# Second x tile queued on SyncE, ScalarE's table and decay rates moved out of the first tile's chain, in a hybrid decoder layer on eight cores

### What does this kernel compute?

```
D_MODEL, BATCH, SEQ, D_FF = 2048, 4, 2048, 8192
def reference(x, norm_mix_w, w_in, ..., norm_final_w):
    h = x
    h = h + hybrid_mixer(rmsnorm(h, norm_mix_w), w_in, ..., w_out)
    h = h + squared_relu_mlp(rmsnorm(h, norm_mlp_w), w_up, w_down)
    return rmsnorm(h, norm_final_w)

# inside hybrid_mixer
q, k, v, g, z, xbc, dt = jnp.split(jnp.einsum('bsd,df->bsf', h, w_in), ...)
xbc = silu(causal_depthwise_conv(xbc, conv_w, conv_b))
a = -jnp.exp(a_log)                       # decay rates, one per head
y_ssd = ssd_chunked(xs, softplus(dt + dt_bias), a, bm, cm) + d_skip * xs
y_ret = retention_chunkwise(rope(q), rope(k), v)
return jnp.einsum('bsf,fd->bsd', concat([norm(y_ret) * silu(g), norm(y_ssd * silu(z))]), w_out)
```

### Which lines change?

SyncE loads x tile 1 behind tile 0 and the constants; GpSimd no longer does, and on odd cores issues the third weight before tiles 5 and 6. ScalarE loads its table by a one-element exponential ahead of its list, and the exponential of the decay rates follows the first `norm`; VectorE negates them after its own first `norm`. The lists of all engines are laid anew. Of these the diff shows the head of the odd cores' lists and the odd cores' ScalarE and VectorE lists around the last blocks.

```diff
 ORDER = {
...
     1: {
         "tensor": """
-            T.0.0@0 T.0.1@1 v0.0@2 T.1.0@3 T.1.1@4 T.2.0@5 T.2.1@6 v0.1@7 v0.2@0 conv.P.b0.0@1 T.3.0@2 T.3.1@3 T.4.0@4
-            T.4.1@5 T.5.0@6 T.5.1@7 pv.1.0@0 v0.3@1 v0.4@2 v0.5@3 conv.P.b0.1@4 pv.1.1@5 T.6.0@6 T.6.1@7 conv.P.x00.0@1
+            T.0.0@0 T.0.1@1 v0.0@2 T.1.0@3 T.1.1@4 v0.1@5 T.2.0@6 T.2.1@7 v0.2@0 conv.P.b0.0@1 T.3.0@2 T.3.1@3 T.4.0@4
+            T.4.1@5 pv.1.0@6 v0.3@7 v0.4@0 pv.1.1@2 T.5.0@3 T.5.1@4 T.6.0@5 T.6.1@1 v0.5@7 conv.P.b0.1@0 v0.6@6
...
         "scalar": """
-            norm.0 v0.0 norm.1 norm.2 norm.3 v0.1 norm.4 v0.2 conv.P.b0.0 norm.5 silu.P.b0.0 norm.6 v0.3 pv.1.0 v0.4 v0.5
+            norm.0 norm.1 v0.0 norm.2 v0.1 norm.3 norm.4 v0.2 conv.P.b0.0 norm.5 v0.3 norm.6 v0.4 pv.1.0 pv.1.1
...
-            sq3.10.1 sq3.11.1 sq3.12.1 sq3.13.1 sq3.14.1 sq3.15.1 root3.1 sq3.8.2 sq3.9.2 sq3.10.2 sq3.11.2 sq3.12.2
+            sq3.10.1 sq3.11.1 sq3.12.1 sq3.13.1 sq3.14.1 sq3.15.1 sq3.8.2 sq3.9.2 root3.1 sq3.10.2 sq3.11.2 sq3.12.2
...
         "vector": """
-            norm.0 T.0.0 T.0.1 v0.0 norm.1 T.1.0 norm.2 T.1.1 T.2.0 T.2.1 v0.1 norm.3 v0.2 norm.4 conv.P.b0.0 T.3.0 norm.5
+            norm.0 T.0.0 T.0.1 norm.1 v0.0 T.1.0 T.1.1 norm.2 v0.1 T.2.0 T.2.1 norm.3 v0.2 norm.4 T.3.0 T.3.1 T.4.0 T.4.1
...
-            dn.3.13.1 ad3.12.1 ad3.13.1 dn.3.14.1 ad3.14.1 dn.3.15.1 ad3.15.1 out.0.1 out.1.1 out.2.1 out.3.1 out.4.1
-            out.5.1 out.6.1 out.7.1 out.8.1 out.9.1 out.10.1 out.11.1 out.12.1 out.13.1 out.14.1 out.15.1 dn.3.8.2
-            dn.3.9.2 dn.3.10.2 ad3.8.2 dn.3.11.2 ad3.9.2 dn.3.12.2 ad3.10.2 dn.3.13.2 ad3.11.2 dn.3.14.2 ad3.12.2
+            dn.3.13.1 ad3.12.1 ad3.13.1 dn.3.14.1 ad3.14.1 dn.3.15.1 ad3.15.1 dn.3.8.2 ad3.8.2 dn.3.9.2 ad3.9.2 out.0.1
+            out.1.1 out.2.1 out.3.1 out.4.1 out.5.1 out.6.1 out.7.1 out.8.1 out.9.1 out.10.1 out.11.1 out.12.1 out.13.1
+            dn.3.10.2 out.14.1 out.15.1 dn.3.11.2 dn.3.12.2 ad3.10.2 dn.3.13.2 ad3.11.2 dn.3.14.2 ad3.12.2 dn.3.15.2
...
@@ scalar_program, norm @@
             a.activation(out=SS[0:r, i, 2:3], in_=SS[0:r, i, 1:2], func=AF.Exp, scale=-0.5).then_inc(rstd, 1)
+            if i == 0:
+                a.activation(out=abc, in_=abc, func=AF.Exp).then_inc(abc_exp, 1)
@@ scalar_program, ahead of the list @@
-        w.wait_ge(cst_in, 16)
-        a.activation(out=abc, in_=abc, func=AF.Exp).then_inc(abc_exp, 1)
+        w.wait_ge(clear_ok, 1)
+        a.activation(out=NWT[:, 31, 3:4], in_=SS[:, 63, 3:4], func=AF.Exp)
@@ vector_program, norm @@
             v.tensor_scalar(out=xb[i % 2][0:k], in0=xst[i][0:k], scalar1=r, scalar2=None, op0=ALU.mult).then_inc(xb_scaled, 1)
+            if i == 0:
+                w.wait_ge(abc_exp, 1)
+                v.tensor_scalar(out=abc, in0=abc, scalar1=-1.0, scalar2=None, op0=ALU.mult).then_inc(abc_ok, 1)
@@ vector_program, ahead of the list @@
-        w.wait_ge(abc_exp, 1)
-        v.tensor_scalar(out=abc, in0=abc, scalar1=-1.0, scalar2=None, op0=ALU.mult).then_inc(abc_ok, 1)
@@ gpsimd_program @@
         weight(0)
-        load_x(1)
         load_x(2)
         weight(1)
         load_x(3)
         load_x(4)
+        weight(2)
+        load_x(5)
+        load_x(6)
         if P:
-            load_x(5)
-            weight(2)
-            load_x(6)
             weight(3)
...
         else:
-            weight(2)
-            load_x(5)
-            load_x(6)
@@ sync_program @@
         q.dma_start(out=xst[0], in_=io["x"][0:128, :]).then_inc(x_in[0], 16)
         q.dma_start(out=CST[:, 0:C_SMALL], in_=io["cst"][:, 0:C_SMALL]).then_inc(cst_in, 16)
+        q.dma_start(out=xst[1], in_=io["x"][128:256, :]).then_inc(x_in[1], 16)
```

More of the change, by code:

```diff
@@ L40 @@
[L40 to L44, removed]
@@ L120 @@
[L120 to L123 removed]
+            T.0.0@0 T.0.1@1 v0.0@2 T.1.0@3 T.1.1@4 v0.1@5 T.2.0@6 T.2.1@7 v0.2@0 conv.S.0.0@1 conv.S.0.1@2 T.3.0@3 T.3.1@4
@@ new lines @@
+            ro.14.k.1@7 yy.13.4 vg.13.5@1 ktr.14@5 mt.6.1@4 ro.14.q.0@0 yy.13.5@3 st.13.5@6 ro.14.q.1@7 vg.14.6@1
+            vg.14.7@5 sc.14.6@2 sc.14.7@4 st.14.6@6 sc.14.8@3 ro.15.k.0@0 yy.14.6@7 yy.14.7 st.14.7@1 ro.15.k.1@2
+            vg.14.8@4 mt.7.1@5 ro.15.q.0@6 yy.14.8@3 ktr.15@1 ro.15.q.1@7 ro.16.k.0@0 ro.16.k.1@2 sc.15.0@4 sc.15.1@5
+            sc.15.2@1 mt.8.1@3 ro.16.q.0@6 vg.15.0@7 ktr.16@0 vg.15.1@2 yy.15.0@4 st.15.0@5 vg.15.2@3 yy.15.1 st.15.1@7
+            ro.16.q.1@0 yy.15.2@1 st.15.2@2 vg.16.3@5 sc.16.3@3 sc.16.4@7 sc.16.5@0 vg.16.4@6 yy.16.3@2 st.16.3@5
@@ new lines @@
+            op.11.0@5 op.12.0@4 op.13.0@2 op.14.0@6 op.15.0@0 op.8.1@1 ms2.0@7 op.9.1@3 op.10.1@5 op.11.1@4 op.12.1@2
+            op.13.1@6 op.14.1@0 op.15.1@1 op.8.2@7 ms2.1@3 op.9.2@5 op.10.2@4 op.11.2@2 op.12.2@6 op.13.2@0 op.14.2@1
+            op.15.2@7 up.0.0.0.0@3 up.0.0.1.0@5 ms2.2@4 up.0.0.0.1@2 up.0.0.1.1@6 up.0.1.0.0@0 up.0.1.1.0@1 up.0.1.0.1@7
+            up.0.1.1.1@3 up.0.0.0.2@5 up.0.0.1.2@4 up.0.1.0.2@2 up.0.1.1.2@6 up.0.2.0.0@0 up.0.2.0.1@1 up.0.2.0.2@7
+            up.0.2.1.0@3 up.0.2.1.1@5 up.0.2.1.2@4 up.0.3.0.0@2 up.0.3.0.1@6 up.0.3.0.2@0 up.0.3.1.0@1 up.0.3.1.1@7
@@ new lines @@
+            up.0.3.1.2@3 up.0.4.0.0@5 up.0.4.0.1@4 up.0.4.0.2@2 up.0.4.1.0@6 up.0.4.1.1@0 up.0.4.1.2@1 up.0.5.0.0@7
+            up.0.5.0.1@3 up.0.5.0.2@5 up.0.5.1.0@4 up.0.5.1.1@2 up.0.5.1.2@6 up.0.6.0.0@0 up.0.6.0.1@1 up.0.6.0.2@7
+            up.0.6.1.0@3 up.0.6.1.1@5 up.0.6.1.2@4 up.0.7.0.0@2 up.0.7.1.0@6 up.0.7.0.1@0 up.0.7.1.1@1 up.0.7.0.2@7
+            up.0.7.1.2@3 dn.0.0.0@5 dn.0.0.1@4 dn.0.0.2@2 dn.0.1.0@6 dn.0.1.1@0 dn.0.1.2@1 dn.0.2.0@7 dn.0.2.1@3
+            dn.0.2.2@5 dn.0.3.0@4 dn.0.3.1@2 dn.0.3.2@6 dn.0.4.0@0 dn.0.4.1@1 dn.0.4.2@7 dn.0.5.0@3 dn.0.5.1@5 dn.0.5.2@4
@@ new lines @@
+            dn.0.6.0@2 dn.0.6.1@6 dn.0.6.2@0 dn.0.7.0@1 dn.0.7.1@7 dn.0.7.2@3 dn.0.8.0@5 dn.0.8.1@4 dn.0.8.2@2 dn.0.9.0@6
+            dn.0.9.1@0 dn.0.9.2@1 dn.0.10.0@7 dn.0.10.1@3 dn.0.10.2@5 dn.0.11.0@4 dn.0.11.1@2 dn.0.11.2@6 dn.0.12.0@0
+            dn.0.12.1@1 dn.0.12.2@7 dn.0.13.0@3 dn.0.13.1@5 dn.0.13.2@4 dn.0.14.0@2 dn.0.14.1@6 up.1.0.0.0@0 dn.0.14.2@1
+            up.1.0.0.1@7 dn.0.15.0@3 up.1.0.0.2@5 dn.0.15.1@4 up.1.0.1.0@2 dn.0.15.2@6 up.1.0.1.1@0 up.1.0.1.2@1
+            up.1.1.0.0@7 up.1.1.0.1@3 up.1.1.0.2@5 up.1.1.1.0@4 up.1.1.1.1@6 up.1.1.1.2@2 up.1.2.0.0@0 up.1.2.0.1@1
@@ new lines @@
+            up.1.2.0.2@7 up.1.2.1.0@3 up.1.2.1.1@5 up.1.2.1.2@4 up.1.3.0.0@6 up.1.3.0.1@2 up.1.3.0.2@0 up.1.3.1.0@1
+            up.1.3.1.1@7 up.1.3.1.2@3 up.1.4.0.0@5 up.1.4.0.1@4 up.1.4.0.2@6 up.1.4.1.0@2 up.1.4.1.1@0 up.1.4.1.2@1
+            up.1.5.0.0@7 up.1.5.0.1@3 up.1.5.0.2@5 up.1.5.1.0@4 up.1.5.1.1@6 up.1.5.1.2@2 up.1.6.0.0@0 up.1.6.0.1@1
+            up.1.6.0.2@7 up.1.6.1.0@3 up.1.6.1.1@5 up.1.6.1.2@4 up.1.7.0.0@6 up.1.7.1.0@2 up.1.7.0.1@0 up.1.7.1.1@1
+            up.1.7.0.2@7 up.1.7.1.2@3 dn.1.0.0@5 dn.1.0.1@4 dn.1.0.2@6 dn.1.1.0@2 dn.1.1.1@0 dn.1.1.2@1 dn.1.2.0@7
@@ new lines @@
+            up.2.0.1.2@1 up.2.1.0.0@7 up.2.1.0.1@3 up.2.1.0.2@5 up.2.1.1.0@4 up.2.1.1.1@2 up.2.1.1.2@6 up.2.2.0.0@0
+            up.2.2.0.1@1 up.2.2.0.2@7 up.2.2.1.0@3 up.2.2.1.1@5 up.2.2.1.2@4 up.2.3.0.0@2 up.2.3.0.1@6 up.2.3.0.2@0
+            up.2.3.1.0@1 up.2.3.1.1@7 up.2.3.1.2@3 up.2.4.0.0@5 up.2.4.0.1@4 up.2.4.0.2@2 up.2.4.1.0@6 up.2.4.1.1@0
+            up.2.4.1.2@1 up.2.5.0.0@7 up.2.5.0.1@3 up.2.5.0.2@5 up.2.5.1.0@4 up.2.5.1.1@2 up.2.5.1.2@6 up.2.6.0.0@0
+            up.2.6.0.1@1 up.2.6.0.2@7 up.2.6.1.0@3 up.2.6.1.1@5 up.2.6.1.2@4 up.2.7.0.0@2 up.2.7.1.0@6 up.2.7.0.1@0
@@ new lines @@
+            up.3.0.0.0@0 dn.2.14.2@1 up.3.0.0.1@7 dn.2.15.0@3 up.3.0.0.2@5 dn.2.15.1@4 up.3.0.1.0@2 dn.2.15.2@6
+            up.3.0.1.1@0 up.3.0.1.2@1 up.3.1.0.0@7 up.3.1.0.1@3 up.3.1.0.2@5 up.3.1.1.0@4 up.3.1.1.1@6 up.3.1.1.2@2
+            up.3.2.0.0@0 up.3.2.0.1@1 up.3.2.0.2@7 up.3.2.1.0@3 up.3.2.1.1@5 up.3.2.1.2@4 up.3.3.0.0@6 up.3.3.0.1@2
+            up.3.3.0.2@0 up.3.3.1.0@1 up.3.3.1.1@7 up.3.3.1.2@3 up.3.4.0.0@5 up.3.4.0.1@4 up.3.4.0.2@6 up.3.4.1.0@2
+            up.3.4.1.1@0 up.3.4.1.2@1 up.3.5.0.0@7 up.3.5.0.1@3 up.3.5.0.2@5 up.3.5.1.0@4 up.3.5.1.1@6 up.3.5.1.2@2
@@ new lines @@
+            op.5.1 ad2.5.1 op.5.2 ad2.5.2 op.6.0 ad2.6.0 op.6.1 ad2.6.1 op.6.2 ad2.6.2 op.7.0 ad2.7.0 op.7.1 ad2.7.1
+            op.7.2 ad2.7.2 op.8.0 ad2.8.0 op.9.0 ad2.9.0 op.10.0 ad2.10.0 op.11.0 ad2.11.0 op.12.0 ad2.12.0 op.13.0
+            ad2.13.0 op.14.0 ad2.14.0 op.15.0 ad2.15.0 op.8.1 hn.0.0 hn.1.0 hn.2.0 hn.3.0 hn.4.0 hn.5.0 hn.6.0 hn.7.0
+            hn.8.0 hn.9.0 hn.10.0 hn.11.0 hn.12.0 hn.13.0 hn.14.0 hn.15.0 ad2.8.1 op.9.1 op.10.1 op.11.1 ad2.9.1 op.12.1
+            ad2.10.1 op.13.1 ad2.11.1 op.14.1 ad2.12.1 ad2.13.1 ad2.14.1 op.15.1 ad2.15.1 op.8.2 ad2.8.2 hn.0.1 hn.1.1
@@ L258 @@
+            ad3.14.2 ad3.15.2 out.0.2 out.1.2 out.2.2 out.3.2 out.4.2 out.5.2 out.6.2 out.7.2 out.8.2 out.9.2 out.10.2
+            out.11.2 out.12.2 out.13.2 out.14.2 out.15.2
         """,
@@ new lines @@
```

(65 more changed lines are left out.)

544 lines of the change are left out of this document (221 added, 323 removed).

### What did one profiled run look like?

One profiled execution on the slowest core, in us unless ns is written; L12 is line 12 of the kernel. 1 busy time (PEld: TensorE's weight loads), 2 busy tenths in 40 slices (PEclk: granted clock), 3 DMA queues, 4 the chain that ended last, 5 costly groups with the idle time before them and its releaser, 6 DMA issues.

```text
span 1641.4 us, 31909 instructions; the slowest of 8 cores (1632.6 to 1641.4 us)
## 1 busy us (share of the span) xinstructions
PE 1587.8 (97%) x12250; PEld 1150.6 (70%) x12250; DVE 766.3 (47%) x1686; ACT 443.9 (27%) x962; POOL 65.8 (4%) x127
## 2 busy tenths in 40 slices
PE   3999999999999999999999999999999999999995
...
DVE  3678665888877555645622222222222222222456
...
PEclk8999999999999999999999999999999999999998
...
## 3 DMA queue, kind: packets, MB, share of 16 engines
...
## 4 chain that ended last, share of the span: by engine, by line
PE 93%; DVE 3%; ACT 1%; issue 1%; DMA 0%; DVEq 0%; SPq 0%; ACTq 0%
PE psum L1351 25%; PE psum L1365 24%; PE psum L1066 9%; PE psum L1020 7%; PE psum L1218 6%; PE psum L1329 6%; PE psum L1253 5%; PE psum L1165 3%; PE psum L1010 2%; PE psum L998 1%; PE psum L1247 1%; DVE arena L2136 1%; DVE arena L1814 0%; DMA arena<-cst 0%; PE psum L1291 0%
## 5 line engine op out<-in xcount | busy, mean ns | idle before, releaser
L1365 PE MATMUL psum<-arena 128*128 128x256 bf16 (+2 forms) x3072 | 412.1, 297 | 0.0
L1351 PE MATMUL psum<-arena 128*128 128x256 bf16 (+2 forms) x3072 | 411.9, 297 | 0.0
L1365 PEld LDWEIGHTS psum<-arena 128*128 128x128 bf16 x3072 | 300.6, 98 | 110.3 <-issue 0.2
L1351 PEld LDWEIGHTS psum<-arena 128*128 128x128 bf16 x3072 | 300.6, 98 | 109.8 <-issue 0.2
L1684 ACT ACTIVATE arena<-psum 128x384 f32<-128x384 f32 (+2 forms) x192 | 83.1, 433 | 632.3 <-PE psum L1351 629.9
L2111 DVE TENSOR_TENSOR arena<-arena 128x384 bf16<-128x384 f32 (+2 forms) x192 | 93.2, 486 | 312.8 <-ACT arena L1684 312.7
L2121 DVE TENSOR_TENSOR arena<-arena,psum 128x256 f32<-128x256 f32 (+2 forms) x192 | 92.2, 482 | 251.7 <-PE psum L1365 250.6
L1066 PE MATMUL psum<-arena 128*128 128x372 bf16 (+3 forms) x1056 | 163.5, 308 | 0.2 <-DVE arena L1957 0.2
L1066 PEld LDWEIGHTS psum<-arena 128*128 128x128 bf16 x1056 | 100.9, 97 | 48.3 <-issue 0.5
L1020 PE MATMUL psum<-arena 128*128 128x256 bf16 (+1 forms) x1008 | 116.1, 274 | 0.0
L1218 PE MATMUL psum<-arena 128*128 128x256 bf16 (+2 forms) x768 | 109.1, 297 | 0.0
...
## 6 DMA issues: line engine op xcount, KB each, us to landing
...
arena<-w_xs POOLq DMA_DIRECT2D x8, 1024.0 KB, 11.1
arena<-w_k POOLq DMA_DIRECT2D x8, 1024.0 KB, 13.1
arena<-w_out POOLq DMA_DIRECT2D x8, 1024.0 KB, 12.0
...
```

The costliest lines, as they stand in the source:

```text
L1351: m = t.matmul(bank(b, width(bl)), lhsT=W(name)[:, dc, f * 128:(f + 1) * 128], rhs=hnT[:, dc, cols(bl)], start=dc == 0, stop=dc == 15)
L1365: m = t.matmul(bank(b, width(bl)), lhsT=W(f"d{fb}{2 * (d // 4) + fc // 8}")[:, fc % 8, (d % 4) * 128:(d % 4 + 1) * 128], rhs=uT[:, fc, col ...
```

### What were the times without the change?

| | us |
|---|---|
| median of 3 runs | 1643.76 |
| the profiled execution's own time | 1642.96 |
| its span (core 7) | 1641.4 |
| PE busy in it | 1587.8 (97%) |
| VectorE busy | 766.3 (47%) |
| ScalarE busy | 443.9 (27%) |

### What was predicted before the run?

PE, busy 97% of the span, bounds the kernel, with VectorE pacing the tail; 6.4 us at the start and 1.8 us in the tail sum to 8.2 off 1643.76, 1635.5, stated as 1635.0 us, range 1629 to 1643.

### Faster or slower?

Run time stayed within half a per cent, down by 0.29%.

| | before | after |
|---|---|---|
| median of 12 runs each, us | 1644.11 | 1639.57 |
| ratio, 95% interval | | 0.9971, 0.9962 to 0.9981 |
| span of core 7 in the profiled execution, us | 1641.4 | 1637.1 |
| the profiled execution's own time, us | 1642.96 | 1639.0 |
| mean span of the four odd cores over the runs compared, us | 1641.4 | 1636.8 |

A forecast was written before the change was run, and what follows sets the result against it.

The forecast's parts named there:

- squaring tile 1 ahead of the evacuation of v0.0: Start, odd cores: tile 1's transposes follow v0.0 without 4.96 us of idle PE; 5.0 us gained.
- 6.4 us together: Start, odd cores: 1.4 us from tile 0's chain plus 5.0 us from tile 1's earlier square.
- The condition: Start: tile 1 lands by about 17 us, which the second SyncE transfer should bring; the 5.0 us depend on it.
- The 1.4 us that were to leave the chain of tile 0: Start: ScalarE's table load and decay-rate exponential, 10.47 to 11.89 us, no longer precede the square of x tile 0.
- Later idle and a clock that rises sooner: Beyond the counted start and tail terms: could add a little gain; counted as none.
- The tail: VectorE's 4.04 us idle before the second block's output scaling takes four additions near 0.46 us each; 1.8 us gained.
- 8.2: Sum in us of the start and tail gains, off 1643.76 us, giving 1635.5 us.
- The even cores were to share the gain: Even cores, 7.5 us shorter, become the limit but share the 1.4 us and earlier tile 1, so don't stop the gain.
- The rival that was named: First 60 us: saturated DMA delays tile 0 and tile 5, lists leave PE waiting; about 1650 us, no chance of its own.

### Why was the prediction right in sign and range, and twice too large?

The prediction said 1635.0 us in a range of 1629 to 1643. Measured were 1639.57 us, a ratio of 0.9971 (0.9962 to 0.9981): faster, inside the range, with a gain of 4.5 us where 8.8 were forecast.

The main cause of the measured gain is the new order at the head of the lists. With that alone the kernel has a ratio of 0.9972 (0.9961 to 0.9983) and its odd cores, which end last, a mean span of 1636.1 us; the full change has 0.9971 and 1636.8 us, for 1641.4 us before. The other parts together add nothing to it. The early table and the later decay rates do gain by themselves, 3.3 us on the odd cores, but mostly the same microseconds.

- The prediction took 5.0 us from squaring tile 1 ahead of the evacuation of v0.0, the first values, and 6.4 us together with the shorter chain of tile 0, if tile 1 landed by about 17 us. The mechanism is right: with the new lists alone the transposes of tile 1 started 5.0 us earlier, without idle PE before them (23.48 for 28.46 us on core 7), and with the full change 5.3 us earlier (23.17). The condition failed: tile 1 was squared at 18.95 us, when it landed. SyncE's queue, which was to bring it sooner, brought it later: with tile 1 loaded by GpSimd behind the first weight, odd cores squared it at 16.5 to 18.9 us in two kernels with the new lists, with SyncE's load at 18.1 to 19.6 us in two others. The first weight came later too, and v0.0 waited 3.61 us for it. The Trainium skill, page "DMA: Bandwidth & Descriptors", section "Issuing engines are not separate DMA queues", says that transfers started by different engines run on the same 16 DMA engines and interleave. The trace agrees: the tile on one queue held up the weight on the other, and the DMA share is 0.95 or more in each 4 us from 12 to 44 us.
- The 1.4 us that were to leave the chain of tile 0 were too few. They are the table load and the exponential; the wait for the constants ahead of these two was not counted, though tile 0 had landed by about 7.6 us and was squared at 11.89. Without that wait the first transposes came 3.5 us earlier (12.60 for 16.09 us). With the table and the decay rates alone the kernel had a ratio of 0.9984 (0.9973 to 0.9994) and its odd cores ended 3.3 us earlier. On top of the new lists, at equal loads, 3.8 us at the first transposes shrank to 2.0 us at those of tile 1 and to 0.3 us near 60 us: the path then mostly runs through the landing of tile 1, and v0.1 and v0.2 behind it took over 3 us on five of eight occasions there, on two of eight without the early table.
- "Later idle and a clock that rises sooner could add a little; I count none": this left out two terms of opposite sign. The clock took away. On core 7 the stretch from the transposes of tile 1 to those of tiles 3 and 4 grew from 13.2 us (28.46 to 41.62) to 16.5 us (23.17 to 39.63): v0.1 and v0.2, now run one by one behind waits of 1.75 and 2.16 us, took 3.75 and 3.64 us. With the head lists alone they took 2.01 us each behind such waits, and the stretch 12.7 us. Keeping PE busy through those waits with small matmuls brought it to 12.7 us on core 7 (23.45 to 36.11), and to 14.8 us on core 5, where the clock fell again; the odd cores' mean span fell from 1636.8 to 1635.7 us. The order added: the transposes of tile 5, for which PE of every odd core had waited 3.56 us, now stand behind other work and wait no more. With both, the odd cores were 2.8 us ahead of the kernel before at the transposes of tiles 3 and 4 and 6.5 us ahead near 60 us. That this is so near the 6.4 us of the forecast is luck.
- The passage from the mixer to the output projection was counted at nothing and lost 1.7 us on the odd cores (5.9 us ahead of the kernel before in front of it, 4.2 us behind it). On core 7 PE stands 3.97 us in one piece there and the granted clock falls to 0.50. With the late lists of before put back nothing is lost there. The late lists' whole cost is 0.7 us, from the transposes of tiles 5 and 6 to the end, as they gain in the tail.
- The tail was to give 1.8 us and gave 0.64 us on core 7. The idle time ahead of the second block's scaling did go, 0.54 us for 4.04, and PE's last wait fell from 4.36 to 3.12 us, but the last reduction then took 1.35 us instead of 0.75. The passage and the tail are most of what is missing from the forecast: 1.7 and 1.2 us of the 3.6 us by which the odd cores' gain, 4.6 us, fell short of 8.2.
- The even cores were to share the gain. With the table alone they did, by 0.9 us (1633.7 to 1632.8 us), but the new lists made them longer, and with the full change their mean span is 1634.3 us. They still did not stop the gain, as forecast: in nine of the ten runs compared an odd core ended last.
- The rival that was named, saturated DMA and late weights, was real in mechanism (3.61 us for the first weight) and wrong in size: it cost a part of the gain and not more.

What stays open is how much of the difference between single odd cores (1634.4 to 1638.8 us) is the clock and how much the arrivals; both change from core to core, and no run here fixed the arrivals. A spread of 3.4 us was there before, too. It was not tried to have tile 1 land earlier, to move its square or the transposes of tile 5 alone, or to find where the odd cores lose 0.6 us between 60 and 117 us.
